# Second FFN of a decoder layer: first units in another order, first copies without the stage-wide wait, state copies at the end of the queue

**Profile.** One profiled execution on the slowest core, in us unless ns is written; L12 is line 12 of the kernel. 1 busy time (PEld: TensorE's weight loads), 2 busy tenths in 40 slices (PEclk: granted clock), 3 DMA queues, 4 the chain that ended last, 5 costly groups with the idle time before them and its releaser, 6 DMA issues.

```text
span 1552.0 us, 25190 instructions; the slowest of 8 cores (1536.9 to 1552.0 us)
## 1 busy us (share of the span) xinstructions
PE 1454.4 (94%) x9341; PEld 865.2 (56%) x9410; DVE 847.2 (55%) x1223; ACT 558.1 (36%) x875; POOL 133.3 (9%) x249
## 2 busy tenths in 40 slices
PE   2999999999999999999999999997999898999995
PEld 1666666444444567766654564444788664444454
DVE  0243324465213466873377676258888335799466
ACT  1221112243112274561137456113555211555324
POOL 2001111110110000000000000000000010001000
PEclk9999999999999999999999999999999999999998
DMA  9989989979757777554567866666465956467722
GB/s 200 161 167 189 202 178 190 183 137 214 145 94 165 145 197 207 154 106 100 97 148 179 227 152 141 129 106 139 82 123 106 179 119 121 69 127 147 162 70 96
DMA packets 94984, 227.08 MB, mean 146 GB/s; under 512 B 10848, under 2 KB 36192, under 8 KB 94688
## 3 DMA queue, kind: packets, MB, share of 16 engines
q0 software_dynamic: 37072, 124.11, 49.5%
q1 hardware_dynamic: 57216, 99.22, 20.5%
q10 hardware_dynamic: 576, 2.14, 0.4%
HBM read 299.64 MB, written 40.11 MB: 219 GB/s over the span
## 4 chain that ended last, share of the span: by engine, by line
PE 81%; DMA 7%; issue 4%; DVE 4%; ACT 3%; SPq 1%; POOL 0%; DVEq 0%; ACTq 0%; POOLq 0%
PE ps L389 55%; PE ps L486 17%; PE ps L723 4%; DMA ring<-ffn_w_in 4%; PE ps L602 3%; DMA VS<-R 2%; DVE VB L1112 1%; DVE VB L1109 1%; PE ps L407 1%; SPq L1916 1%; DMA XS<-tp_dr 1%; DVE hB L1109 1%; ACT L792 1%; ACT rstd_sb L792 1%; DMA cwv<-tp_dr 1%
## 5 line engine op out<-in xcount | busy, mean ns | idle before, releaser
L389 PE MATMUL ps<-R,ring 128*128 128x348 bf16 (+1 forms) x2229 | 382.4, 331 | 10.9 <-DMA ring<-ffn_w_in 8.6
L389 PEld LDWEIGHTS ps<-R,ring 128*128 128x128 bf16 x2240 | 218.4, 98 | 168.9 <-issue 11.8
L389 PE MATMUL ps<-hB,ring 128*128 128x512 bf16 x1311 | 294.9, 382 | 10.8 <-ACT scr L792 4.2
L792 ACT ACTIVATE scr<-ps 128x1024 f32<-128x1024 f32 (+3 forms) x176 | 142.5, 810 | 382.2 <-PE ps L389 323.2
L389 PE MATMUL ps<-hA,ring 128*128 128x348 bf16 x1824 | 276.1, 310 | 4.0 <-ACT scr L792 2.1
L389 PEld LDWEIGHTS ps<-hA,ring 128*128 128x128 bf16 x1824 | 176.1, 97 | 98.4 <-issue 5.8
L389 PEld LDWEIGHTS ps<-hB,ring 128*128 128x128 bf16 x1344 | 131.4, 98 | 167.6 <-issue 16.0
L1109 DVE TENSOR_TENSOR R<-ps,scr 128x1024 bf16<-128x1024 f32 (+2 forms) x64 | 69.5, 1096 | 200.5 <-PE ps L389 162.0
L792 ACT ACTIVATE scr<-VB 128x1044 f32<-128x1044 f32 (+3 forms) x56 | 51.5, 919 | 307.5 <-DVE VB L1112 115.2
L1112 DVE SCALAR_TENSOR_TENSOR VB<-ps,modT,XS 128x1044 f32<-128x1044 f32 (+4 forms) x48 | 44.6, 931 | 88.0 <-PE ps L389 59.8
L1717 POOL DMA_DIRECT2D ring<-ffn_w_in x88 | 46.9, 538 | 436.4 <-PE ps L389 203.8
(11 more groups left out here) (211 smaller groups left out, 1694.8 us busy)
## 6 DMA issues: line engine op xcount, KB each, us to landing
ring<-ffn_w_in POOLq DMA_DIRECT2D x88, 512.0 KB, 8.6
ring<-w_in POOLq DMA_DIRECT2D x40, 512.0 KB, 8.6
ring<-ffn_w_out POOLq DMA_DIRECT2D x48, 352.0 KB, 8.1
ring<-w_ada POOLq DMA_DIRECT2D x28, 512.0 KB, 11.0
XS<-tp_dr SPq DMA_DIRECT2D x48, 288.0 KB, 4.2
tp_dr<-VS SPq DMA_DIRECT2D x32, 288.0 KB, 9.3
XS<-x_b SPq DMA_DIRECT2D x16, 512.0 KB, 9.4
VS<-R SPq DMA_DIRECT2D x128, 64.0 KB, 6.7
```

The lines of the kernel that those rows point to most:

```text
L389: ins = e.matmul(o, lt, rt[:, c0:c0 + n], start=(k == 0), stop=(k == nk - 1))
L792: e.activation(out=out, in_=in_, func=func, bias=bias, scale=scale).then_inc(*A.mark(*keys))
```

**Timings so far.**

| | us |
|---|---|
| time, median of 3 (lowest, highest) | 1556.15 (1552.07, 1643.0) |
| the profiled execution's own time | 1553.5 |
| its span, slowest core (all cores 1536.9 to 1552.0) | 1552.0 |
| TensorE busy | 1454.4 (94%) |
| VectorE busy | 847.2 (55%) |
| ScalarE busy | 558.1 (36%) |
| share of TensorE in the chain that ended last | 81% |
| stage f2a, first product to last | 1064.9 to 1227.4 |
| stage f2b, first product to last | 1306.4 to 1455.5 |
| tail | 1455.5 to 1552 |

**Computes.**

```python
def swiglu(h, w_in, w_out):
    gt, up = jnp.split(h @ w_in, 2, axis=-1)
    return (jax.nn.silu(gt) * up) @ w_out

def decoder_layer(...):
    ...
    x = layer_norm(DN_ALPHA * x + FFN_RES * gt1 * swiglu(h, ffn1_w_in, ffn1_w_out), ln1_g, ln1_b)
    h = x * (1 + sc2) + sh2
    m, new_conv, new_pool = hybrid_mixer(h, conv_prev, pool_prev, pos0, ...)
    x = layer_norm(DN_ALPHA * x + gt2 * m, ln2_g, ln2_b)
    h = x * (1 + sc3) + sh3
    x = layer_norm(DN_ALPHA * x + FFN_RES * gt3 * swiglu(h, ffn2_w_in, ffn2_w_out), ln3_g, ln3_b)
    return x, new_conv, new_pool
```

**Modification.** TensorE: in each of the two stages the units 0 and 1 are issued in a fixed order, in which p1 of unit 1 and p5 of unit 0 come before p6 of unit 0, p6 of unit 1 before p4 of unit 0, and the layer norm's hook after p6 of unit 1. ScalarE: the wait for the sums stands no longer at the head of the stage but before s167 of unit 0; both s1 copies come first; s16 of unit 0 goes into two chunks of the other group's `h` buffer in place of the scratch. SyncE: the two state copies are issued in the tail, behind the first residual loads.

```diff
             def __init__(self, g, hh, tbuf, other, xb, yb, cb):
...
+                self.first = other[:, 6:8, :].rearrange("p c n -> p (c n)").bitcast(F32)
...
             def snap(self, name, u):
-                return snap[name][u % 2][:, 0:self.H]
+                return (self.first if name == "s16" and u == 0 else snap[name][u % 2])[:, 0:self.H]
...
-                for u in range(FC + 1):
+                p1(0)
+                p1(1)
+                p5(0)
+                p6(0)
+                p2(0)
+                p7(0)
+                p6(1)
+                hook(0)
+                p4(0)
+                p3(0)
+                p2(1)
+                p7(1)
+                for u in range(2, FC + 1):
                     if u < FC:
                         p1(u)
...
-            def winograd(q, st, behind, hook):
-                for sig, key in behind:
-                    sig.wait_ge(e, key)
-
+            def winograd(q, st, ln, hook):
...
                 for u in range(FC + 1):
-                    if u < FC:
+                    if u < FC and u != 1:
                         take_snap("s1", 1, "m1", u)
+                    if u == 0:
+                        take_snap("s1", 1, "m1", 1)
                     if u > 0:
                         hook(u - 1)
                     if u < FC:
                         take_snap("s16", 6, "hid", u)
                     if u > 0:
                         silu("s16", "c12", "z12", u - 1)
+                    if u == 0:
+                        V.wait_ge(e, ("sum", ln))
                     if u < FC:
                         take_snap("s167", 7, "hid", u)
                         silu("s1", "c11", "z11", u)
...
             for j in range(FC):
                 bg.step(1)
-                if j == 16:
-                    e.dma_start(out=ncs_d[:, :, :], in_=sconv[:, 1:30, :]).then_inc(*DM("sshift").mark(0, step=16))
-                    e.dma_start(out=nps_d[:, :, :], in_=spool[:, 1:15, :]).then_inc(*DM("sshift").mark(1, step=16))
             bg.drain()
...
             for part in range(3):
                 for c in range(len(YSLOTS[part])):
                     feed_tail(part, c)
+            e.dma_start(out=ncs_d[:, :, :], in_=sconv[:, 1:30, :]).then_inc(*DM("sshift").mark(0, step=16))
+            e.dma_start(out=nps_d[:, :, :], in_=spool[:, 1:15, :]).then_inc(*DM("sshift").mark(1, step=16))
             for part, (r0, rn) in enumerate(TPARTS):
```

More of the change, by code:

```diff
@@ L208, in emit, with __init__ @@
         class Quad:
-            def __init__(self, g, hh, tbuf, xb, yb, cb):
+            def __init__(self, g, hh, tbuf, other, xb, yb, cb):
                 self.H = (NP + SW if g.s else NP) // 2
@@ L226, in snap @@
             def snap(self, name, u):
-                return snap[name][u % 2][:, 0:self.H]
+                return (self.first if name == "s16" and u == 0 else snap[name][u % 2])[:, 0:self.H]
             def split(self, a):
                 return a.rearrange("p (t n) -> p t n", n=self.w)
-        QA = Quad(GA, h_t["a"], xs_bf, ([0, 1], [2, 3]), [6, 7], [4, 5])
-        QB = Quad(GB, h_t["b"], VS, ([0], [1]), [2], [3])
+        QA = Quad(GA, h_t["a"], xs_bf, h_t["b"], ([0, 1], [2, 3]), [6, 7], [4, 5])
+        QB = Quad(GB, h_t["b"], VS, h_t["a"], ([0], [1]), [2], [3])
         def wblock(v):
@@ L1061, in scalar_program @@
             bg.add(ln(GB, "2b", "ln2_b", 6, GB.tiles, [(V, ("cn", "mb", 15))], 4))
-            winograd(QA, "f2a", [(V, ("sum", "2b"))], lambda u: bg.step(1) if paced("f2a", u) else None)
+            winograd(QA, "f2a", "2b", lambda u: bg.step(1) if paced("f2a", u) else None)
             bg.drain()
@@ L1067, in scalar_program @@
             bg.add(ln(GA, "3a", "ln3_b", None, GA.tiles, [(V, ("lnv", "2b", 7))]))
-            winograd(QB, "f2b", [(V, ("sum", "3a"))], lambda u: bg.step(1) if paced("f2b", u) else None)
+            winograd(QB, "f2b", "3a", lambda u: bg.step(1) if paced("f2b", u) else None)
             bg.drain()
```

**Forecast.** TensorE was taken to bound the second FFN. Gains of 10 us (stage starts) and 6 (gap), less 7 (tail), made 9 us less: from 1556 to 1547 us, 8 in 10 between 1537 and 1557.

**Effect.** About level: a run takes 0.37% more time than it did.

| | before | after |
|---|---|---|
| time, median of 20 executions, us | 1552.51 | 1558.4 |
| ratio of after to before, 95% interval | | 1.0037 [1.0025, 1.0048] |
| span of the slowest core in the profile, us | 1552.0 | 1555.7 |
| mean span of the 8 cores, us | 1544.1 | 1550.9 |

The change made the kernel slower, by 0.4%.

A forecast was written before the change was run, and what follows sets the result against it.

The forecast's parts named there:

- The starts of the two stages: Start of f2a and f2b: ScalarE's first copy about 3.5 us earlier, two products filling TensorE's gap; 5 us gained each, 10 together.
- VectorE's weight sums: Start of both stages: VectorE's unchanged order holds back unit 0's third product 1 to 2 us, about what the clock gives back.
- The gap in the middle of f2a: TensorE's 4.16 us gap without a releaser during the state copies' flight; moving the copies removes about 6 us, slow clock included.
- the slow clock behind it: After the gap in f2a: TensorE's slow clock costs an estimated 2 us more, counted in the 6 us gain.
- The tail: Last stage: the state copies return ahead of the residual loads in the same queue; a cost of 7 us taken.
- a queue that serves in order: Tail: third residual load lands about 20 us late, TensorE stalls 10 to 14 us; weighed about equally with shared bandwidth.
- shared bandwidth: Tail: the copies only share bandwidth with the residual loads, costing 0 to 3 us; weighed about equally with in-order service.
- the strongest way to the other side: Tail: copies block the queue over 24.3 us as the tail's weights load too; stall reaches 20 us, kernel takes 1560 us.
- some 9 us of slack: Tail: the third residual load can land some 9 us late before TensorE stalls, under in-order service.

**Why the prediction was wrong.**

I predicted 1547 us, 9 us less than the 1556 us that three executions had given for before; twenty give 1552.51 us, and 1558.4 us for the change, 0.37% more by the ratio. The main cause is the place of the two state copies (2.82 MB, HBM to HBM) at the start of the tail, the last stage, group b's output products: the load of the residual for the tail's third output stands behind them, VectorE waits 25 us for it on the slowest core, and TensorE stops for 12.0 to 17.6 us on every core. With the copies put back into stage f2a and all else as changed, the tail fell from 114.5 to 97.3 us and the time from 0.4% above before to 0.45% below it. With the copies left in the tail but issued some 30 us later, behind the loads of its first part, the time was 1543.23 us, 0.84% below.

**The starts of the two stages: right in f2b, over-sized in f2a.** I took 5 us for each of the two input products stages, since ScalarE's first copy need not wait for the layer norm's sums and two products fill the gap. The products of group b (f2b) became 5.2 us shorter in the mean, those of group a (f2a) 4.2 us; but on the seven cores of before that lack the gap of the next paragraph, f2a lasted 155.1 us against 151.8 after the change, so the start itself is worth some 3.3 us there. TensorE's first wait fell from 7.70 to 4.57 us in f2a and from 6.53 to 2.84 us in f2b. VectorE's weight sums took back 2.16 and 1.86 us, about the 1 to 2 us forecast. I had missed two things in f2a. The second product waits 2.41 us for a bank that VectorE still reads, and on the slowest core the clock gave back nothing: behind the waits it was granted at 0.63 for 4.6 us, where it had been at 0.56 for 3.1 us in before.

**The gap in the middle of f2a: right as to its cause, over-sized.** I had read one gap of 4.16 us without a releaser, during the copies' flight, and took it and the slow clock behind it, 6 us, as a gain on every core. In the profile before, only the slowest core had it: its f2a lasted 162.3 us, those of the others 154.5 to 155.8. With the copies put back, four of eight cores had such a gap, of 2.4 to 4.9 us; in all kernels with the copies in the tail, none of the cores had one. So it shows on 5 of 16 cores with the copies in f2a and on none of 40 with them in the tail: it comes with the copies, and not on every core. The time is that of the slowest core, so it still counts there: putting the copies behind the tail's first loads instead of into f2a took the time from 1548.34 to 1543.23 us. I had read one core alone. The traces also show what TensorE most likely waits for in it: in each of the five gaps a 16 KB packet of the queue that the profile calls "instruction" lands, among the copies' packets, and TensorE goes on 1.0 to 1.6 us later; no run tried it.

**The tail: the step that failed.** I weighed two cases: a queue that serves in order, 10 to 14 us of stall, and shared bandwidth, 0 to 3 us, and took 7. The tail grew by 16.7 us in the mean, and both cases were judged wrongly: the slack of the waiting load, which sets the first, and the price of sharing, which is the second. I had named the way it went, a queue blocked for over 24.3 us and 1560 us in the end, but only as the strongest way to the other side, outside the sum.

First, the slack. I gave that load, the third of the tail's first part, some 9 us of slack and showed no working for it; the one time that I had read was the median of 4.8 us over eight such loads. The third load is issued while the tail's last weights and seven 96 KB loads are under way, and in the profile before it took 11.8 us on the slowest core and was already late: VectorE waited 7.40 us for it, and on six of eight cores TensorE 0.5 to 1.8 us. There was no slack left: in the change TensorE's stall is VectorE's wait less 7.7 us on every core (17.62 and 25.36 us on the slowest), and of these 7.7 us before had used up 7.40.

Second, sharing the DMA engines is not cheap. With the copies on ScalarE's DMA queue, so that no load stood behind them in its own, the stall was 15.7 to 18.8 us, no smaller. The DMA engines serve the queues in turn by packet, as these runs show: in 6 us in the midst of the copies' long packets (56 or 58 KB) the queues of copies, weights and loads passed 30, 31 and 31 packets; with the same copies in packets of 512 bytes they passed 274, 276 and 275 in 6 us, and the stall fell to 3.6 to 10.3 us at an equal number of bytes. So loads in packets of 0.7 KB got one of them through for each packet of the copies. On "DMA: Bandwidth & Descriptors", in the section on queues, rings and completion order, the Trainium skill states that each DMA engine goes round the queues that have work and changes only at the end of a packet; these counts agree with it. The same page, in its section on issuing engines, says that they are not separate DMA queues but all run on the same 16 engines and interleave; the stall on ScalarE's queue agrees. In the change the order inside the queue comes on top: the seven loads ahead of the copies land after 18.0 us in place of 11.7, then the copies pass in one block, 2.96 MB in 13 us with what runs beside them in the queue, and then the load. With short packets in SyncE's own queue, ahead of the load, the stall stayed at 13.2 to 17.3 us, though there SyncE's long issue also held the load back.

Over the pause TensorE's granted clock was also lower: 0.65 over the gap and 0.69 in the 5.7 us behind it, where ten products took 4.03 us, 1.8 us more than at the pace ahead of it. So the tail grew by more than the stall.

**What to carry to other kernels.**

A long copy with no deadline still needs its place chosen: it belongs where the next load in its queue, and those of all other queues, have slack, not merely where its own end is free. Another queue does not hide it while its packets are long. Read the slack of a transfer from its own instance in the trace, with what is in flight beside it, and not from the median of its group; and look at a gap on all cores before it is put into the sum.

**What was not expected of the hardware.**

- Queues that all have packets waiting pass equal numbers of them, whatever their length: 30, 31 and 31 in 6 us where 21 of the 30 had 56 or 58 KB, 274, 276 and 275 in 6 us with packets of 512 bytes. The copies of 2.82 MB between HBM tensors held back another queue's packets of 0.7 KB to 16 a microsecond over their whole flight (401 in 25.5 us); cut short they let 49 a microsecond through (1270 in 26 us).
- Cut that finely, the second copy's issue held its engine for 28.48 us on ScalarE and 22.82 us on SyncE.
- TensorE's gap without a releaser of 2.4 to 4.9 us while these copies are in flight in f2a: on one core of eight and on four of eight, in the two kernels that issue them there, before the same instruction each time. A 16 KB packet of the "instruction" queue lands in each gap, 1.0 to 1.6 us before TensorE goes on; without copies in f2a this packet lands 4.2 to 5.4 us ahead of the same instruction (40 cores). That TensorE waits for it is an inference; no run tried it.
